# Decoder layer: mixer output and query projection over two groups of tokens, with the residual step between their slabs

**Profile.** The page is one execution under the profiler, slowest core; times in us unless marked ns, Lnnn a source line. Parts: engine busy times, 40 slices in busy tenths (PEclk is TensorE's granted clock), DMA queues, the critical chain, the costliest instruction groups (busy, mean ns, idle before and its releaser), DMA issues.

```text
span 3468.1 us, 61104 instructions
## 1 busy us (share of the span) xinstructions
PE 3243.7 (94%) x24674; PEld 3069.6 (89%) x24674; DVE 1858.3 (54%) x2523; ACT 1208.1 (35%) x1718; POOL 271.7 (8%) x291
## 2 busy tenths in 40 slices
PE   7999999998798899698799779999999999999996
PEld 6789999996588899698369779999999999999996
DVE  4543244426766621723512588888888886322224
ACT  5433233326112222312112455555555554321222
POOL 0000000001312022300102100000000000000002
PEclk9999999999799899899999889999999999999998
DMA  7552333322200133324742333333343334432323
GB/s 262 169 178 87 91 91 92 91 67 63 73 1 0 66 104 93 139 91 159 290 152 91 122 110 115 117 117 119 111 123 115 115 121 141 141 110 92 102 91 117
DMA packets 400603, 393.02 MB, mean 113 GB/s; under 512 B 20427, under 2 KB 362716, under 8 KB 392879
## 3 DMA queue, kind: packets, MB, share of 16 engines
q1 hardware_dynamic: 386010, 311.51, 29.2%
q0 software_dynamic: 11920, 69.55, 5.6%
q10 hardware_dynamic: 2576, 10.62, 0.9%
HBM read 357.93 MB, written 33.95 MB: 113 GB/s over the span
## 4 chain that ended last, share of the span: by engine, by line
PE 63%; DVE 7%; ACT 1%; issue 1%; DMA 1%; DVEq 0%; POOL 0%; ACTq 0%; POOLq 0%
PE ps L2108 15%; PE ps L2497 14%; PE ps L2466 8%; PE ps L2468 8%; PE ps L2467 8%; PE ps L2248 2%; PE ps L2429 2%; PE ps L2257 1%; PE ps L2263 1%; DVE cache L1802 1%; DVE branch L1740 0%; DVE x_low L1745 0%; DMA h_in<-h_mid 0%; DVE x_last L2040 0%; DMA cache<-in_cache_mem_k 0%
## 5 line engine op out<-in xcount | busy, mean ns | idle before, releaser
L1397 DVE TENSOR_TENSOR w_low<-w_raw,w_high 128x1024 fp32r<-128x1024 f32 x260 | 319.3, 1229 | 837.4 <-ACT w_high L879 837.2
L2466 PE MATMUL ps<-set_high,w_hi 128*128 128x260 f32 x2464 | 701.0, 284 | 17.8 <-DVE set_low L1917 11.8
L2468 PE MATMUL ps<-set_high,w_lo 128*128 128x260 f32 x2464 | 698.7, 284 | 0.0
L2467 PE MATMUL ps<-set_low,w_hi 128*128 128x260 f32 x2464 | 698.7, 284 | 0.0
L2108 PE MATMUL ps<-x_high,w_high 128*128 128x260 f32 x3104 | 628.5, 284 | 32.7 <-DVE x_low L1745 24.4
L2108 PE MATMUL ps<-x_low,w_high 128*128 128x260 f32 x3104 | 626.4, 283 | 0.0
L2108 PE MATMUL ps<-x_high,w_low 128*128 128x260 f32 x3104 | 625.1, 283 | 0.0
L879 ACT ACTIVATE w_high<-w_raw 128x1024 fp32r<-128x1024 f32 x260 | 275.2, 1060 | 768.7 <-PE ps L2108 644.4
L2108 PEld LDWEIGHTS ps<-x_high,w_high 128*128 128x128 f32 x3104 | 479.4, 190 | 37.5 <-issue 21.9
L2466 PEld LDWEIGHTS ps<-set_high,w_hi 128*128 128x128 f32 x2464 | 466.5, 189 | 20.4 <-DVE set_low L1917 12.2
L2108 PEld LDWEIGHTS ps<-x_low,w_high 128*128 128x128 f32 x3104 | 482.2, 190 | 0.0
(11 more groups left out here) (440 smaller groups left out, 4179.0 us busy)
## 6 DMA issues: line engine op xcount, KB each, us to landing
w_raw<-in_w_in SPq DMA_DIRECT2D x96, 512.0 KB
raw<-in_ffn_w_up SPq DMA_DIRECT2D x176, 256.0 KB, 2.9
raw<-in_ffn_w_gate SPq DMA_DIRECT2D x176, 256.0 KB, 3.2
raw<-in_ffn_w_down SPq DMA_DIRECT2D x176, 256.0 KB, 3.0
w_raw<-in_xa_wk SPq DMA_DIRECT2D x32, 512.0 KB
w_raw<-in_xa_wv SPq DMA_DIRECT2D x32, 512.0 KB
w_raw<-in_w_out SPq DMA_DIRECT2D x32, 512.0 KB
w_raw<-in_xa_wq SPq DMA_DIRECT2D x32, 512.0 KB
```

The costliest lines, as they stand in the source:

```text
L1397: dve.tensor_tensor(w_low[:, slot], w_raw[:, (g.slab0 + jj) % RAW], w_high[:, slot].bitcast(F32), ALU.subtract).then_inc(sem("w_low_ready" ...
L2466: pe.matmul(ps[:, bank, 0:HALF], high, set_high[:, kp, x], start=kp == 0, stop=False)
L2467: pe.matmul(ps[:, bank, 0:HALF], high, set_low[:, kp, x], start=False, stop=False)
L2468: ins = pe.matmul(ps[:, bank, 0:HALF], low, set_high[:, kp, x], start=False, stop=kp == KP - 1)
```

**Starting point.**

| | before |
|---|---|
| median of three runs | 3470.19 us (3468.01 to 3470.96) |
| profiled execution, its own time | 3469.76 us |
| its span in the trace | 3468.1 us |
| TensorE matmul busy | 3243.7 us (94%), 24674 matmuls |
| TensorE weight load busy | 3069.6 us (89%) |
| VectorE busy | 1858.3 us (54%) |
| ScalarE busy | 1208.1 us (35%) |
| GpSimd busy | 271.7 us (8%) |
| DMA | 393.02 MB, mean 113 GB/s |

**Task.**

```python
def rmsnorm(x, w):
    x32 = x.astype(F32)
    y = x32 * lax.rsqrt(jnp.mean(x32 * x32, axis=-1, keepdims=True) + EPS)
    return (y * w.astype(F32)).astype(x.dtype)

def mixer(xn, lru_conv, lru_h, gdn_conv, gdn_S, p):
    proj = xn @ p['w_in']
...
    mixed = jnp.concatenate([lru_out, o.reshape(B, L, GDN_V_WIDTH).astype(xn.dtype)], axis=-1)
    return mixed @ p['w_out'], lru_conv, lru_h, gdn_conv, S.astype(xn.dtype)

def cross_attn(xn, mk, mv, p):
    q = (xn @ p['xa_wq']).reshape(B, L, XA_HEADS, XA_HEAD_DIM)
    s = jnp.einsum('blhd,bmhd->bhlm', q.astype(F32), mk.astype(F32)) * (XA_HEAD_DIM ** -0.5)
    pr = jax.nn.softmax(s, axis=-1)
    o = jnp.einsum('bhlm,bmhd->blhd', pr.astype(mv.dtype), mv).reshape(B, L, XA_WIDTH)
    return o @ p['xa_wo']

def decoder_layer(x, lru_conv, lru_h, gdn_conv, gdn_S, mk, mv, p):
    m, lru_conv, lru_h, gdn_conv, gdn_S = mixer(rmsnorm(x, p['norm_mix_pre']), lru_conv, lru_h, gdn_conv, gdn_S, p)
    x = x + rmsnorm(m, p['norm_mix_post'])
    c = cross_attn(rmsnorm(x, p['norm_xa_pre']), mk, mv, p)
    x = x + rmsnorm(c, p['norm_xa_post'])
    f = swiglu(rmsnorm(x, p['norm_ffn_pre']), p)
    x = x + rmsnorm(f, p['norm_ffn_post'])
    return x, lru_conv, lru_h, gdn_conv, gdn_S
```

**Patch.** The output projection and the query projection each run twice over their weights: first for the 264 tokens from 256 on (with the sample tokens), then for the first 256. The weights are loaded and split in each pass. A slab has 24 matmuls, of 264 or 256 columns. Group 0's residual step is done in pieces between the slabs of the output projection's second pass, group 1's between those of the query projection's first pass: in each slab an engine takes a chunk that the engine ahead of it did one slab before. The squares of the branch are taken on ScalarE from PSUM and those of the new x on ScalarE, and both are added up on VectorE in pairs of chunks; GpSimd no longer takes part in these sums. The turns of x lie between the last 17 slabs of the output projection's first pass. The high and low parts of the normed x have tiles of their own for each group. The store of x to memory is in four parts, and the load of the memory keys waits for the first pass of the query projection.

The core of the diff:

```diff
+        GROUP = [slice(SEQ // 2, T), slice(0, SEQ // 2)]
+        GN = [T - SEQ // 2, SEQ // 2]
+        M1 = M0 + 2 * NC * GN[0] * 4 - CH
+        W0 = M1 + CH
...
-        g_out = Gemm("out", plain(i["w_out"], 2, 0), DB // 2, 2, SL, NC, x_high, x_low)
-        g_q = Gemm("q", plain(i["xa_wq"], 2, 0), DB // 2, 2, SL, NC, x_high, x_low)
+        g_out = [Gemm(f"out{g}", plain(i["w_out"], 2, 0), DB // 2, 2, SL, NC, x_high, x_low, tokens=GROUP[g]) for g in range(2)]
+        g_q = [Gemm(f"q{g}", plain(i["xa_wq"], 2, 0), DB // 2, 2, SL, NC, q_high[g], q_low[g], tokens=slice(0, GN[g])) for g in range(2)]
         g_o = Gemm("o", plain(i["xa_wo"], 2, 0), DB // 2, 2, SL, NC, x_high, x_low)
-        gemms = [g_wk, g_wv, g_lx, g_ly, g_qkv, g_z, g_bg, g_out, g_q, g_o]
+        gemms = [g_wk, g_wv, g_lx, g_ly, g_qkv, g_z, g_bg, *g_out, *g_q, g_o]
...
+        SLABS = DB * SL
+        TURN0 = SLABS - XT
+        def piece(p, p0):
+            return next((c for c in range(NC) if p0 + 4 * c // 3 == p), None)
+        O_BANK = g_out[0].acc(1) * 4
...
...
+            def post_root(g):
+                act.wait_ge(sem("post_mean"), g + 1)
+                act.activation(ssum[:, GROUP[g]], ssum[:, GROUP[g]], ACT.Sqrt).then_inc(sem("post_rooted"), 1)
+            def new_root(g):
+                act.wait_ge(sem("new_mean"), g + 1)
+                act.activation(xsum[:, GROUP[g]], xsum[:, GROUP[g]], ACT.Sqrt).then_inc(sem("new_rooted"), 1)
+            def take_branch(g, j):
+                b = acc_ready(g_out[g], 0, j)
+                acc = ps[:, b:b + 2, 0:GN[g]]
+                if g * DB + j:
+                    act.wait_ge(sem("post_added"), g * DB + j)
+                act.activation(post_sq[:, :, 0:GN[g]], acc, ACT.Square).then_inc(sem("post_squared"), 1)
+                act.activation(branch[g][:, 2 * j:2 * j + 2], acc, ACT.Copy).then_inc(sem("acc_taken"), 1)
+            def x_turn_taken(k):
+                act.wait_ge(*after("x_turned", k + 1))
+                t, b = x_order[k // 4], k % 4
+                if t < TT:
+                    act.activation(xt[:, 4 * b:4 * b + 4, t * P:(t + 1) * P],
+                                   ps[:, b + b // 2 * 2 + 2, :].rearrange("p (c t) -> p c t", c=4), ACT.Copy).then_inc(sem("x_turns_taken"), 1)
+                else:
+                    act.activation(xt[:, :, SEQ:T], ps[:, b + b // 2 * 2 + 2, 0:NC * B].rearrange("p (c t) -> p c t", c=NC),
+                                   ACT.Copy).then_inc(sem("x_turns_taken"), 1)
+            def new_high(g, c):
+                w = NORM["norm_xa_pre"] + c
+                act.wait_ge(sem("x_new"), g * NC + c + 1)
+                act.activation(q_high[g][:, c], xt[:, c, GROUP[g]], ACT.Copy, scale=par[:, w:w + 1]).then_inc(sem("norm_high"), 1)
+                if g * NC + c >= 4:
+                    act.wait_ge(sem("new_added"), (g * NC + c) // 2 - 1)
+                act.activation(new_sq[:, c % 4, 0:GN[g]], xt[:, c, GROUP[g]], ACT.Square).then_inc(sem("new_squared"), 1)
+            for p in range(SLABS):
+                split_high(g_out[0], 0, p + SPLIT)
+                if p > TURN0:
+                    x_turn_taken(p - TURN0 - 1)
+                if p % SL == SL - 1:
+                    take_branch(0, p // SL)
+            for p in range(SLABS):
+                split_high(g_out[1], 0, p + SPLIT)
+                if p == 0:
+                    x_turn_taken(XT - 1)
+                if p == 3:
+                    post_root(0)
+                if piece(p - 1, 5) is not None:
+                    new_high(0, piece(p - 1, 5))
+                if p % SL == SL - 1:
+                    take_branch(1, p // SL)
+            for p in range(SLABS):
+                split_high(g_q[0], 0, p + SPLIT)
+                if p == 2:
+                    new_root(0)
+                if p == 5:
+                    post_root(1)
+                if piece(p - 1, 7) is not None:
+                    new_high(1, piece(p - 1, 7))
+            for p in range(SLABS):
+                split_high(g_q[1], 0, p + SPLIT)
+                if p == 2:
+                    new_root(1)
...
...
+            def post_mean(g):
+                dve.wait_ge(sem("post_summed"), g + 1)
+                dve.tensor_scalar(ssum[:, GROUP[g]], ps[:, 3, 0:GN[g]], 1.0 / D, EPS, ALU.mult, ALU.add).then_inc(sem("post_mean"), 1)
+            def post_rstd(g):
+                dve.wait_ge(sem("post_rooted"), g + 1)
+                link(dve.reciprocal(ssum[:, GROUP[g]], ssum[:, GROUP[g]]))
+            def new_mean(g):
+                dve.wait_ge(sem("new_summed"), g + 1)
+                dve.tensor_scalar(xsum[:, GROUP[g]], ps[:, 7, 0:GN[g]], 1.0 / D, EPS, ALU.mult, ALU.add).then_inc(sem("new_mean"), 1)
+            def new_rstd(g):
+                dve.wait_ge(sem("new_rooted"), g + 1)
+                link(dve.reciprocal(xsum[:, GROUP[g]], xsum[:, GROUP[g]]))
+            def weigh(g, c):
+                w = NORM["norm_mix_post"] + c
+                dve.scalar_tensor_tensor(branch[g][:, c], branch[g][:, c], par[:, w:w + 1], ssum[:, GROUP[g]],
+                                         ALU.mult, ALU.mult).then_inc(sem("post"), 1)
+            def new_chunk(g, c):
+                if c == 0:
+                    weigh(g, 0)
+                if c + 1 < NC:
+                    weigh(g, c + 1)
+                dve.wait_ge(sem("post"), g * NC + c + 1)
+                dve.tensor_tensor(xt[:, c, GROUP[g]], xt[:, c, GROUP[g]], branch[g][:, c], ALU.add).then_inc(sem("x_new"), 1)
+            def new_low(g, c):
+                w = NORM["norm_xa_pre"] + c
+                dve.wait_ge(sem("norm_high"), g * NC + c + 1)
+                dve.scalar_tensor_tensor(q_low[g][:, c], xt[:, c, GROUP[g]], par[:, w:w + 1],
+                                         q_high[g][:, c].bitcast(F32), ALU.mult, ALU.subtract).then_inc(sem("norm_low"), 1)
+                if c % 2:
+                    k = (g * NC + c) // 2
+                    dve.wait_ge(sem("new_squared"), 2 * k + 2)
+                    pair = new_sq[:, c % 4 - 1:c % 4 + 1, 0:GN[g]]
+                    if c == 1:
+                        if g:
+                            dve.wait_ge(sem("new_summed"), g)
+                        dve.tensor_copy(new_acc[:, :, 0:GN[g]], pair).then_inc(sem("new_added"), 1)
+                    else:
+                        dve.wait_ge(sem("new_added"), k)
+                        dve.tensor_tensor(new_acc[:, :, 0:GN[g]], new_acc[:, :, 0:GN[g]], pair, ALU.add).then_inc(sem("new_added"), 1)
+            def add_post(g, j):
+                k = g * DB + j
+                dve.wait_ge(sem("post_squared"), k + 1)
+                if j == 0:
+                    if g:
+                        dve.wait_ge(sem("post_summed"), g)
+                    dve.tensor_copy(post_acc[:, :, 0:GN[g]], post_sq[:, :, 0:GN[g]]).then_inc(sem("post_added"), 1)
                 else:
...
+                    dve.wait_ge(sem("post_added"), k)
+                    dve.tensor_tensor(post_acc[:, :, 0:GN[g]], post_acc[:, :, 0:GN[g]], post_sq[:, :, 0:GN[g]], ALU.add).then_inc(sem("post_added"), 1)
+            def scale_q(g, j):
+                dve.wait_ge(sem("slab_used"), g_q[g].slab(0, (j + 1) * SL - 1) + 1)
+                b = g_q[g].acc(j) * 4
+                r = xsum[:, GROUP[g]].rearrange("p (a t) -> p a t", a=1).to_broadcast([P, 2, GN[g]])
+                dve.tensor_tensor(q_t[g][:, 2 * j:2 * j + 2], ps[:, b:b + 2, 0:GN[g]], r, ALU.mult).then_inc(sem("acc_taken"), 1)
+            for p in range(SLABS):
+                split_low(g_out[0], 0, p + SPLIT)
+                if p % SL == 0 and p:
+                    add_post(0, p // SL - 1)
+            for p in range(SLABS):
+                split_low(g_out[1], 0, p + SPLIT)
+                if p == 0:
+                    add_post(0, DB - 1)
+                if p == 2:
+                    post_mean(0)
+                if p == 4:
+                    post_rstd(0)
+                    dve.wait_ge(*after("x_turns_taken", XT))
+                if p % SL == 0 and p:
+                    add_post(1, p // SL - 1)
+                if piece(p, 5) is not None:
+                    new_chunk(0, piece(p, 5))
+                if piece(p - 2, 5) is not None:
+                    new_low(0, piece(p - 2, 5))
+            for p in range(SLABS):
+                split_low(g_q[0], 0, p + SPLIT)
+                if p == 0:
+                    add_post(1, DB - 1)
+                if p == 1:
+                    new_mean(0)
+                if p == 3:
+                    new_rstd(0)
+                if p == 4:
+                    post_mean(1)
+                if p == 6:
+                    post_rstd(1)
+                if p % SL == SL - 1:
+                    scale_q(0, p // SL)
+                if piece(p, 7) is not None:
+                    new_chunk(1, piece(p, 7))
+                if piece(p - 2, 7) is not None:
+                    new_low(1, piece(p - 2, 7))
```

(173 more changed lines are left out.)

52 lines of the change are left out of this document (12 added, 40 removed).

**Forecast.** TensorE was taken to bound the kernel; of 51 us to hide, 9 (turns), 2 (sums), 5 (start) and 5 (stalls) come off, leaving 30 us gained. Predicted 3440 us, range 3426 to 3455 us.

**Effect.** The edit hardly moved the run time (-0.41%).

| | before | after |
|---|---|---|
| median of eight runs | 3470.01 us (3464.94 to 3472.13) | 3455.11 us (3453.79 to 3461.61) |
| ratio to before | | 0.9959 (95% interval 0.995 to 0.9969) |
| span of the profiled execution | 3468.1 us | 3452.2 us |
| TensorE matmul busy | 3243.7 us | 3248.9 us |
| VectorE busy | 1858.3 us | 1945.3 us |

The changed kernel is faster, by 14.9 us where 30 us were forecast. Its median lies just outside the range of 3426 to 3455 us.

What follows compares the result with a forecast made beforehand.

Steps and rivals of the forecast that it cites:

- 183 us of own work in each projection, and some 51 us between them to hide: Output to query projection: each projection's 1536 matmuls need about 183 us; some 51 of 233.6 us are not projection work.
- Turns and sums come back on TensorE for 9 and 2 us: On TensorE's path: about 9 us of turns of x and 2 us of sums return, subtracted from the 51 us.
- The start costs 5 us more: First slabs, now 24 matmuls and 2.85 us each: low parts and the next weight split make the start 5 us dearer.
- The queue of low parts: At the start: four low parts of the mixed input, 2.24 us each, come one after another with four products between.
- The denser splits fit, with 5 us of stalls: Per slab: a split path of about 2.4 us leaves 0.4 us spare; fullest slabs and reciprocals exceed it, 5 us stalls.
- the 380 of the forecast: VectorE's half-width residual operations: about 0.38 us each, half of the full width's 750 ns.
- Doubled weight loads cost nothing in the sum: Both projections: every weight is loaded and split twice, one slab per 2.85 us; the sum has no term for loads.
- a rival spread evenly over all slabs: Splits, residual pieces and doubled loads don't fit; 128 slabs take 0.3 us longer each, about 3478 us; chance of slower 0.04.
- A slab of half the width takes 2.85 us: Both projections: with 24 instead of 48 matmuls a slab lasts 2.85 us.

**Why the prediction had the direction right and the size wrong.**

The kernel became faster because the residual step between the output and the query projection, some 51 us on TensorE's path, now runs under matmuls. That is shown: with half of that step's chunks put back between the projections the kernel took 3482.1 us against 3455.1 us (the kernel before took 3469.0 us beside it), and TensorE stood idle for 25.3 us between them.

The gain was 14.9 us, half of the 30 forecast, because weight slabs came late where bulk loads met the denser weight stream (9.9 us, which the forecast had at nothing), the first slabs lost more than allowed for, and slabs and sums were dearer. The steady slab before (48 matmuls) is 5.714 us, so 128 slabs of half the matmuls should take 365.7 us. The stage (from the end of the first low part to the last weight split) took 418.6 us before, 52.8 more than that, and 403.3 us after, 37.6 more. From the spacing of the weight splits, one a slab, those 37.6 us come apart:

| piece | forecast us | measured us | how read |
|---|---|---|---|
| turns of x | 9 | 7.8 | 16 slabs of 3.36 instead of 2.94, and 1.08 for the sample tokens |
| sums on TensorE | 2 | 4.0 | 1.45 + 0.86 + 0.85 + 0.85 |
| first four slabs | 5 more than before | 9.2, 7.0 more than before | 20.95 us for 4 x 2.94; before, 13.6 us for 2 x 5.71 |
| slabs held up by VectorE's pieces | 5 | 1.6 | four slabs, 0.3 to 0.4 longer each, and small change |
| weight loads behind the load of x | none | 2.4 | 11.2 us for three slabs of 2.94 |
| weight loads behind the loads of keys | none | 7.5 | 15.9 us for three slabs of 2.88, and 0.26 |
| slabs of other widths | none | 5.1 | 2.94 us at 264 columns, 2.83 and 2.88 at 256, against 2.857 |

The stage gained 15.2 us, 14.8 less than the 30 forecast. The loads hold 9.9 of these, the widths 5.1, the start 2.0 and the sums 2.0; against that stand 3.4 us for the stalls and 1.2 for the turns, which came cheaper (the pieces are rounded, and what could be hidden was 50.7 us against the 51 of the forecast).

Point by point, with what the forecast said in a few words ahead:

- 183 us of own work in each projection, and some 51 us between them to hide: right. The stage held 52.8 us beyond its matmuls, 2.2 of them in its own first two slabs.
- Turns and sums come back on TensorE for 9 and 2 us: the turns took 7.8. The sums took twice the forecast: four sums in place of two, each with 0.85 us or more for four matmuls.
- The start costs 5 us more: it cost 7.0 more (9.2 us against 2.2), so this term was too small. The queue of low parts was seen and the clock was not. The third slab's weight split stood behind the last low part and TensorE was idle from 1196.2 to 1199.9 us, so that the granted clock fell to 0.50 again for another 5 us or so, as it had been at the very start; that slab took 5.8 us instead of 2.9. With the split put ahead of the last low part the clock stayed at 1.00, the first four slabs took 16.6 us instead of 20.9, and the stage was 4.4 us shorter. The Trainium skill, "TensorE: Matmul & The Clock Gate", section "What's actually happening", says that the array's clock has these two levels and that idling brings the lower one back; the trace agrees.
- The denser splits fit, with 5 us of stalls: they fit better than that, with 1.6 us. A half-width operation took 485 ns and not the 380 of the forecast, but in a row the next one started after some 0.40 us. VectorE fell behind in four slabs, two with a reciprocal of 1.8 us beside another piece and two with a scaling of q beside four pieces of the residual step.
- Doubled weight loads cost nothing in the sum: this is the step that failed. The forecast tested the doubled weights against ScalarE and VectorE and named the loads only as a rival spread evenly over all slabs; they cost 9.9 us. In the steady stretches the loads kept up. They failed at two spots where a bulk load of 4 MB met them: the load of x, and 2 MB of memory keys with 2 MB of cached keys. There the DMA engines were full at 423 GB/s and ScalarE waited 3.5 and 6.6 us for a slab. In the kernel before, the same load of x met a slab needed only every 5.7 us, and nobody waited. The memory keys met no weights there: their load went out at 1385.1 us, in the residual step. The change moved it to 1490.8 us, into the dense stream, so the second loss may come in part from that move; no run put this load back into its old place. With the loads of keys spread out and held back the kernel took 3447.9 us and the stage was 7.3 us shorter; with the load of x spread too, ScalarE waited for no weights in the stage, which was 2.2 us shorter again by the trace. The Trainium skill, "DMA: Bandwidth & Descriptors", section "Queues, rings and completion order", says that a DMA engine takes turns between the queues that have work, a packet at a time; the trace agrees in so far as the weights (from SyncE's queue) slowed down, to 1.05 MB in 14 us, and did not stop while GpSimd's load of x moved 4.13 MB.
- A slab of half the width takes 2.85 us: that held for 256 columns. At 264 columns it took 2.94, and the two groups don't balance out: 5.1 us in all. This is read from the traces and no run changed it.

With both loads spread and the split moved, the kernel took 3443.0 us, within 3 us of the 3440 forecast, and the stage 389.5 us, 29.0 less than before. So the forecast's account of what could be hidden was sound, and of the missing 15 us these edits together gave back 12 (13.8 of the stage; 11 against the kernel before in the same runs). That the time lands so near 3440 is partly luck: widths and sums cost 7.1 us more than forecast, and stalls and turns 4.6 us less.

**What to carry to other kernels.**

When a change makes a stream denser, check its prefetch against the worst moment and not the mean: a prefetch of four slabs that rode out a 4 MB load at one slab per 5.7 us did not at one per 2.9 us. List every bulk transfer that falls into the stage, also one that the change itself moves there, and issue it in parts at points where the stream has room. Price an idle spell of TensorE with the slow clock that can follow: here 3.7 us cost another 2.9, and 4.7 us cost 2.9 too. Shorter spells went both ways: 2.1 us idle behind the load of x left the clock of the changed kernel at 1.00, but in the kernel before, 2.1 us ahead of the turns of x was followed by 0.50 from about 1380 to 1383 us, and 2.6 us in the residual step by 0.50 as well. Waits of 1.5 and 1.7 us left it at 1.00. And put the split that feeds the next matmul ahead of preparation that is needed only later.

**What the runs showed that was not expected.**

- Half-width VectorE operations cost 65% of the full width's time: 485 ns at 264 and 256 columns against 750 ns at 520. By the distance from one start to the next in a row of them it was 0.40 against 0.67 us, 60%.
- A slab of 24 matmuls of 256 columns took 2.80 to 2.85 us (2.9 now and then) where the moving operand was a slice of the wide tile (rows of 520 tokens) and 2.88 us where it was a tile of 256 tokens of its own, in every trace of the changed kernel and its edits. No run separated the operand's layout from what else differs between these two passes.
- Parts of the program that no edit touched moved between executions: the first low part of the mixed input ended at 1187.8, 1190.4, 1191.4, 1191.6, 1191.9 and 1194.6 us in the six traces. Spans of single executions that differ by 5 us say little; the length of the stage does.
